# Two pairs of merge-gate tiles computed as two by two blocks with seven products

**Profiler page.** One profiled execution on the slowest core, in us unless ns is written; L12 is line 12 of the kernel. 1 busy time (PEld: TensorE's weight loads), 2 busy tenths in 40 slices (PEclk: granted clock), 3 DMA queues, 4 the chain that ended last, 5 costly groups with the idle time before them and its releaser, 6 DMA issues.

```text
span 2661.4 us, 36328 instructions
## 1 busy us (share of the span) xinstructions
PE 2612.6 (98%) x13644; PEld 2197.4 (83%) x13644; DVE 1295.8 (49%) x2731; ACT 1081.5 (41%) x2206; POOL 1011.5 (38%) x730
## 2 busy tenths in 40 slices
PE   9999999999999999999999999999999999999998
PEld 7788887888888888888887888788888888888887
DVE  5683468622444365533346825595234443655323
ACT  4594118602444525511226921294024444354111
POOL 3373426433433242233324734363343352412332
PEclk9999999999999999999999999999999999999999
DMA  6001110021121231112420011100211114111122
GB/s 197 16 9 38 50 36 21 2 71 41 44 55 44 63 100 31 40 40 68 141 64 10 9 48 48 41 8 21 60 43 44 48 44 113 48 40 31 50 107 91
DMA packets 201416, 138.02 MB, mean 52 GB/s; under 512 B 20968, under 2 KB 187496, under 8 KB 201208
## 3 DMA queue, kind: packets, MB, share of 16 engines
q1 hardware_dynamic: 186236, 129.14, 17.1%
q10 hardware_dynamic: 15008, 6.56, 0.9%
HBM read 120.77 MB, written 19.10 MB: 53 GB/s over the span
## 4 chain that ended last, share of the span: by engine, by line
PE 87%; ACT 7%; DVE 4%; issue 1%; POOL 1%; DMA 1%; ACTq 0%; POOLq 0%; DVEq 0%; SPq 0%
PE ps L985 25%; PE ps L948 10%; PE ps L950 10%; PE ps L949 10%; PE ps L1189 4%; PE ps L1051 3%; PE ps L1053 3%; PE ps L1052 3%; PE ps L1250 2%; PE ps L1162 2%; PE ps L1163 2%; PE ps L1174 2%; PE ps L1212 2%; ACT prob L1604 2%; ACT pt_slots L1749 1%
## 5 line engine op out<-in xcount | busy, mean ns | idle before, releaser
L2487 POOL CAST wh<-wraw 128x1024 fp32r<-128x1024 f32 (+3 forms) x148 | 166.4, 1124 | 1324.7 <-PE ps L985 633.1
L948 PE MATMUL ps<-xh,wh 128*128 128x512 f32 x1072 | 420.2, 392 | 2.2 <-ACT pt_split L1835 2.2
L950 PE MATMUL ps<-xh,wl 128*128 128x512 f32 x1072 | 417.5, 389 | 0.0
L949 PE MATMUL ps<-xl,wh 128*128 128x512 f32 x1072 | 417.1, 389 | 0.0
L2489 POOL TENSOR_TENSOR wl<-wraw,wh 128x1024 fp32r<-128x1024 f32 (+3 forms) x148 | 389.8, 2634 | 11.9
L985 PE MATMUL ps<-xh,wh 128*128 128x512 f32 x912 | 373.1, 409 | 2.6 <-DVE yl L2088 1.1
L985 PE MATMUL ps<-xh,wl 128*128 128x512 f32 x912 | 363.4, 399 | 0.0
L985 PE MATMUL ps<-xl,wh 128*128 128x512 f32 x912 | 362.7, 398 | 0.0
L1659 ACT ACTIVATE gs<-ps 128x512 f32<-128x512 f32 x96 | 57.0, 598 | 521.0 <-PE ps L950 517.7
L948 PEld LDWEIGHTS ps<-xh,wh 128*128 128x128 f32 x1072 | 201.3, 188 | 43.8 <-ACT pt_split L1835 3.0
L950 PEld LDWEIGHTS ps<-xh,wl 128*128 128x128 f32 x1072 | 201.2, 188 | 42.2
(11 more groups left out here) (310 smaller groups left out, 5337.9 us busy)
## 6 DMA issues: line engine op xcount, KB each, us to landing
wraw<-in_w_in_dram SPq DMA_DIRECT2D x128, 512.0 KB, 3.9
acc<-in_x_dram SPq DMA_DIRECT2D x16, 512.0 KB, 7.5
wraw<-in_w_branch_dram SPq DMA_DIRECT2D x64, 128.0 KB, 4.0
wraw<-in_w_out_dram SPq DMA_DIRECT2D x16, 512.0 KB, 3.6
dil_out<-cst ACTq DMA_DIRECT2D x96, 66.0 KB, 1.6
toep<-toep_row SPq DMA_DIRECT2D x16, 256.0 KB
xres<-acc SPq DMA_DIRECT2D x8, 512.0 KB, 2.6
acc<-xres SPq DMA_DIRECT2D x8, 512.0 KB, 7.6
```

What stands on the lines that cost most here:

```text
L948: pe.matmul(dst, ah, bh, start=i == 0, stop=False)
L949: pe.matmul(dst, ah, bl, start=False, stop=False)
L950: last = pe.matmul(dst, al, bh, start=False, stop=i == len(ks) - 1)
L2487: inc(pool.tensor_copy(high, raw), w_hi[l])
```

**Old kernel.**

- median of three runs: 2663.66 us
- the profiled execution: 2663.23 us
- its span in the profile: 2661.4 us
- TensorE matmul busy: 2612.6 us (98%)
- VectorE busy: 1295.8 us (49%)
- ScalarE busy: 1081.5 us (41%)
- GpSimd busy: 1011.5 us (38%)
- TensorE's share of the chain that ended last: 87%
- mean granted TensorE clock: 0.997

**Task.**

```python
for l in range(2):
    xn = rms_norm(x, norm_g[l])                      # 1024 tokens x 1024
    ..., gate_path, merge_logits = split(xn @ w_in[l])
    y_a, y_b, y_c, y_d = four attentions             # 256 wide each
    y = concat([y_a, y_b, y_c, y_d]) * silu(gate_path)
    branch = einsum("bsnc,ncd->bsnd", y.reshape(b, s, 4, 256), w_branch[l])
    gates = sigmoid(merge_logits.reshape(b, s, 4, 1024))
    x = x + sum(gates * branch, axis=2) @ w_out[l]
return rms_norm(x, final_norm_g)
```

**Change tried.** For the second attention, channel tiles 4 to 7 are taken in pairs. A pair's gate product is a two by two block product: the blocks of the left factor are one channel tile by one half of the input channels (A11, A12, A21, A22), those of the right factor are one half of the input channels by one half of the tokens (B11 to B22). Strassen's scheme, in Winograd's form, forms the four result blocks from seven products: four sums of weight blocks (GpSimd), four sums of input blocks (T1 to T4, formed once per layer by VectorE and GpSimd, high parts copied by ScalarE, rests by VectorE), and sums of the products in PSUM and `sig` (ScalarE and VectorE). A block product is 12 matmuls. GpSimd splits seven 512-column operands per pair and the two tiles' rows on their own, in place of two tiles of 1280 columns. Memory is borrowed from `att`, `bk_plain`, `prob`, `ptsb`, `rope_b`, `rows_buf` and `biasb`; since T4 lies in `biasb`, the bias loads of the dilated attention wait for the last block, and its first two weight tiles are issued ahead of them. Three groups of semaphores become one counter each for both layers.

```diff
+        BLOCK_BANKS = ((4, 5, 0, 1, 2), (3, 0, 2, 5, 4))
+        BLOCK_SLOTS = (0, 1, 2, 3, 0, 1, 2, 3, 0, 1, 0, 1, 2, 3)
...
@@ block.sync
+                for t in dil_passes[0]["tiles"][:2]:
+                    load_tile(t)
                 sp.wait_ge(toep_stored, 16 * (T5_HEADS + 1))
+                sp.wait_ge(block_done, (l + 1) * BLOCKS)
                 load_bias(0)
                 load_bias(1)
...
@@ block.tensor
+                    def block(i, dst, xs, first=True):
+
+                        i += OPERANDS * pair
+                        pe.wait_ge(block_split, l * BLOCKS + i + 1)
+                        buffer, ks = block_operand(i, t0)
+                        for k in range(4):
+                            (ah, al), (bh, bl) = (w[:, buffer, ks.start + k, :] for w in (wh, wl)), xs[k]
+                            pe.matmul(dst, ah, bh, start=first and k == 0, stop=False, skip_group_check=True)
+                            pe.matmul(dst, ah, bl, start=False, stop=False, skip_group_check=True)
+                            ins = pe.matmul(dst, al, bh, start=False, stop=k == 3, skip_group_check=True)
+                        inc(ins, block_done)
...
+                    block(0, a, given(0, 0))
+                    pe.wait_ge(t_made, made + 12)
...
+                    block(1, b, summed(T2))
+                    pe.wait_ge(t_made, made + 14)
...
+                    block(2, c, summed(T3))
+                    pe.wait_ge(block_copied, (l + 1) * T_COPIES + 2 * l + pair + 1)
+                    block(3, a, given(1, 0), False)
+                    rows(0, t0, 0)
+                    pe.wait_ge(t_made, made + 8)
...
+                    block(4, d, summed(T1))
+                    pe.wait_ge(t_made, made + 15)
+                    block(5, e, summed(T4))
+                    rows(1, t0 + 1, 1)
+                    pe.wait_ge(block_added, PAIR_SUMS * (2 * l + pair) + 1)
+                    block(6, d, given(1, 1), False)
+                    rows(2, t0 + 1, 0)
+                    rows(3, t0, 1)
...
@@ block.scalar, in the attention's steps and the merge
+                            if n == BLOCKED and s == u1 + 1:
+                                t_copied(T1, 3)
+                            if n == BLOCKED and s == u1 + 2:
+                                t_copied(T2, 5)
...
+                        if n == BLOCKED and i == 6:
+                            t_copied(T3, 10)
+                        if n == BLOCKED and i == 7:
+                            t_copied(T4, 11)
...
@@ block.vector, in the attention's steps and the merge
+                            if s == u1 + 1:
+                                t_first_parts()
                             if begun(s - 4):
                                 pair_added((s - 4) // 2)
                             if begun(s - 2):
                                 rest_part(s - 2, 0)
+                            if s == u1 + 1:
+                                t_first()
...
+                            if s == u1 + 2:
+                                t_second()
...
+                        if n == BLOCKED and i == 4:
+                            t_third_low()
+                            t_rests(T1, 1)
+                        if n == BLOCKED and i == 5:
+                            t_third()
+                        if n == BLOCKED and i == 6:
+                            t_fourth()
+                            t_rests(T2, 2)
+                        if n == BLOCKED and i == 7:
+                            t_rests(T3, 4)
+                            t_rests(T4, 5)
...
+                        step(dve.tensor_tensor(sig[:, 0, :], b, sig[:, 0, :], ALU.add))
+                        dve.wait_ge(block_done, done + 3)
+                        step(dve.tensor_tensor(sig[:, 1, :], c, sig[:, 0, :], ALU.add))
+                        merged_block(0, c0, 0, 3)
...
@@ block.gpsimd
+                    def operand(i, raw):
...
+                        high, rest = wh[:, buffer, ks, :], wl[:, buffer, ks, :]
+                        settled(pool.tensor_copy(high, raw))
+                        inc(pool.tensor_tensor(rest, raw, high.bitcast(F32), ALU.subtract), block_split)
...
+                    pool.wait_ge(raw_in[t0 % 2], 16 * loads_by(t0, l))
+                    pool.wait_ge(raw_in[t1 % 2], 16 * loads_by(t1, l))
+                    operand(0, a11)
+                    split_before = l * BLOCKS + pair * OPERANDS
+                    settled(pool.tensor_tensor(w_sum, a21, a22, ALU.add))
+                    settled(pool.tensor_tensor(a21, a11, a21, ALU.subtract))
+                    pool.wait_ge(block_split, split_before + 1)
+                    settled(pool.tensor_tensor(a11, w_sum, a11, ALU.subtract))
+                    operand(1, a11)
+                    operand(2, a21)
+                    pool.wait_ge(block_split, split_before + 3)
+                    settled(pool.tensor_tensor(a21, a12, a11, ALU.subtract))
+                    operand(3, a12)
+                    inc(rows(t0), w_split[l])
+                    operand(4, w_sum)
+                    operand(5, a22)
+                    operand(6, a21)
+                    inc(rows(t1), w_split[l])
```

More of the change, by code:

```diff
@@ L206, in build @@
         aqT = aq_flat[:, :].rearrange("p (h s) -> p h s", h=HEADS)
+        bk_plain = lent("bk_plain", [P, 4 * S], F32)
+        bk_split = lent("bk_split", [P, 4 * S])
         bk_stack = sb("bk_stack", [P, 2, 2, S], F32R)
@@ L281, in build, with blocks @@
         fin_g = att[:, 0:D]
+        def blocks(a):
+            return a.rearrange("p (k t) -> p k t", t=HALF)
+        rope_flat = rope_b[:, :, :, :].rearrange("p t a c -> p (t a c)")
+        four = slice(0, 4)
+        T1, T2, T3, T4 = range(4)
+        t_rest = [(blocks(a), blocks(r)) for a, r in (
+            (att[:, 0:4 * HALF], att_split[:, 0:4 * HALF]),
+            (bk_plain[:, 4 * HALF:8 * HALF], bk_split[:, 4 * HALF:8 * HALF]),
+            (pt_wup[:, :], prob_split[:, 4 * HALF:8 * HALF]),
+            (prob_flat, prob_split[:, 0:4 * HALF]))]
+        t_high = [[(ks, blocks(a), blocks(r)) for ks, a, r in parts] for parts in (
+            [(four, att[:, 4 * HALF:8 * HALF], att_split[:, 4 * HALF:8 * HALF])],
+            [(four, bk_plain[:, 0:4 * HALF], bk_split[:, 0:4 * HALF])],
+            [(slice(0, 2), rope_flat, rope_split[:, :]),
+             (slice(2, 4), rows_buf[:, 0:2 * HALF], rows_split[:, 0:2 * HALF])],
+            [(four, bias_flat[:, 0:3 * HALF], bias_split[:, :])])]
+        w_sum = rows_buf[:, 2 * HALF:3 * HALF].rearrange("p (k c) -> p k c", k=4)
         squares = att[:, 2 * S:4 * S].rearrange("p (b n) -> p b n", b=2)
@@ L356, in build @@
         pair_gated = each_layer("pair_gated")
-        yn_set = each_layer("yn_set")
+        yn_set = sem("yn_set")
         dil_stored = [sem(f"dil_stored{k}") for k in range(4)]
         dil_in = [sem(f"dil_in{k}") for k in range(2)]
-        dil_diff = each_layer("dil_diff")
-        dil_exp = each_layer("dil_exp")
+        dil_diff = sem("dil_diff")
+        dil_exp = sem("dil_exp")
+        block_split = sem("block_split")
+        block_done = sem("block_done")
+        block_copied = sem("block_copied")
+        block_added = sem("block_added")
+        t_parted = sem("t_parted")
+        t_made = sem("t_made")
         yh_set = each_layer("yh_set")
@@ L724, in used @@
             signal, count = tile_used_at[t]
+            if signal is None:
+                return block_done, l * BLOCKS + count
             return signal[l], count
@@ L754, in fill_tokens, with block_operand @@
                     lambda bank: bank.rearrange("p (l c) -> p l c", c=r))
+        BLOCKED, BLOCKS_FROM = 1, 4
+        OPERANDS = 7
+        BLOCK_BANKS = ((4, 5, 0, 1, 2), (3, 0, 2, 5, 4))
+        BLOCK_SLOTS = (0, 1, 2, 3, 0, 1, 2, 3, 0, 1, 0, 1, 2, 3)
+        BLOCKS = len(BLOCK_SLOTS)
+        T_PARTS, T_STEPS, T_COPIES, PAIR_SUMS = 2, 15, 5, 3
+        block_tiles = branches[BLOCKED]["merge_tiles"][BLOCKS_FROM:]
+        def block_operand(i, pair_tile):
+            slot = BLOCK_SLOTS[i]
+            return (pair_tile + slot // 2) % 2, slice(4 * (slot % 2), 4 * (slot % 2) + 4)
+        for t, n in zip(block_tiles[-2:], (BLOCKS - 2, BLOCKS)):
+            tile_used_at[t] = None, n
+        tile_used_at[block_tiles[0]] = tile_used_at[block_tiles[1]]
         DIL_PER_SLOT = len(branches[2]["passes"]) * 8 // 4
@@ L895, in _ @@
                         load_bias(2)
-                    for t in p["tiles"]:
+                    for t in p["tiles"][0 if i else 2:]:
                         load_tile(t)
@@ L1265, in dense_attention, with block_pair, given, summed @@
                         pe.wait_ge(o_freed_dve[l], v["o_count"])
+                def block_pair(pair, t0, m0):
+                    a, b, c, d, e = (ps[:, bank, :] for bank in BLOCK_BANKS[pair])
+                    made = l * T_STEPS
+                    def given(part, half):
```

(174 more changed lines are left out.)

16 lines of the change are left out of this document (13 added, 3 removed).

**Predicted.** TensorE was taken to bound the kernel where the change acts: 10.8 us of matmuls removed, less 2 x 0.8 us for the attention's tail and GpSimd's slack, saves 9.2 us, about 2654.5 us, range 2652 to 2661.

**Effect.** The kernel needs nearly the same time, 0.27% more.

The changed kernel takes 2670.80 us, the median of ten runs (2668.81 to 2671.55), beside 2663.74 us for the kernel before on the same chip: a ratio of 1.0027, 95% interval 1.0018 to 1.0036. It is 7 us slower; the forecast was 9 us faster.

A forecast was written before the change was run, and what follows sets the result against it.

The forecast's parts named there:

- What was removed: TensorE's gate matmuls: 24 fewer per layer, 48 in all at 0.225 us, 10.8 us off the path that sets the end.
- The attention's tail: VectorE forms the first two token sums there, 5.6 us in idle times of 5.05 and 6.53; 0.3 us a layer charged.
- The later sums fall into the 5.38 us gaps: VectorE's remaining token sums fit its 5.38 us idle times between two products; no charge.
- the tight one: GpSimd's seven operands, four sums and two row sets: about 21 us a pair, against 24.3 us of TensorE's 108 matmuls.
- bad case: Small GpSimd steps cost half as much again, about 30 us a pair; TensorE waits some 12 us a layer; 2677 us.
- The slack of the second pair: Second pair starts only once its last tile lands, 3.9 us or more after first pair's last split; 0.5 us a layer.

**Why the prediction was wrong.**

**The main cause.** VectorE and GpSimd were set to work at the same time on operands in SBUF, and each held the other up. With VectorE's steps for the sums of input blocks (T1 to T4) in the merge kept in number, size and place, but one of their two sources taken from PSUM (so that the sums hold other numbers), the kernel took 2655.7 us instead of 2670.8. A 128x2048 step of VectorE went from 6.52 to 2.29 us and GpSimd's 128x512 weight sum from 3.23 to 1.30 us. That is 15 us for the contention, against a gain of 8 us that the scheme has without it (2655.7 beside 2663.8 us).

**What was removed: right.** The forecast was 48 matmuls at 0.225 us, 10.8 us. The matmul count fell by 48, and with the sums of input blocks left out the kernel took 2654.7 beside 2664.0 us, 9.4 us less.

**The attention's tail: the right outcome from a wrong count.** The forecast put two VectorE steps of at most 2.8 us into idle times of 5.05 and 6.53 us. There were five. Four took 2.27 to 2.29 us, and the fifth 4.38 us beside a GpSimd subtraction. They spread over three idle times, of which the forecast had listed two, and the steps behind them started where they had in the kernel before (514.27 for 514.43, 521.69 for 521.65). That there was room was luck.

**"The later sums fall into the 5.38 us gaps": the step that failed.** The forecast put VectorE's work for T1 to T4 inside the merge at nothing, without counting its steps, because VectorE stood idle 5.38 us between two products. Ten steps went there. Alone they would have fitted: with one source in PSUM they took 16.4 us in all (six of 1.21, four of about 2.29), and the merge's eighth product, the last before those of the blocks, came on time. Together with GpSimd they did not. From 533.55 us to the end of that product VectorE had no idle time, and the product came at 571.56 instead of 560.75 us, its time in the kernel before. The profile before had already shown the sign of it, in the merge of tiles 4 to 7 (a group with its count, busy us and mean ns; two rows of VectorE's timeline):

```profile
L2110 DVE TENSOR_TENSOR acc<-acc,gs 128x512 f32<-128x512 f32 x8 | 7.6, 955 | 0.3
...
560.75 0.69 DVE L2109 TENSOR_TENSOR gs<-ps,gs 128x512 f32<-128x512 f32 x1 [5.39 <-ACT gs L1659]
...
602.28 2.80 DVE L2110 TENSOR_TENSOR acc<-acc,gs 128x512 f32<-128x512 f32 x1
```

VectorE's addition with both sources in SBUF took 0.69 us seven times and 2.80 us once, beside a GpSimd subtraction that ran from 602.14 to 604.53 us, while the product from PSUM was 0.69 us throughout. I read past that spread.

**GpSimd "the tight one", with an operand at 1.9 us: the right place, the wrong price.** Alone, its steps cost what was forecast (0.61 + 1.30 us an operand, 1.3 to 1.7 a sum). In the changed kernel the same steps of the first pair took up to 2.6 us a cast and 3.2 us a sum, its work for that pair lasted 32.5 us without a pause where 21 was forecast, and the pair's second block product waited 1.5 us for its split. The forecast's bad case, small GpSimd steps half as dear again and 30 us a pair, named the engine and nearly the price of this first pair, but not the reason; the second pair, with VectorE's steps over, took about 23 us. The slack of the second pair was also a little smaller than reckoned: 1.1 to 1.2 us of wait for its second block product in the runs without contention, where 0.5 us a layer was charged.

**What was not in the sum: the clock.** Per layer the contention cost TensorE three pauses, 1.7 + 1.4 + 3.4 us in layer 0. Behind the third the granted clock stood at 1.2 GHz for some microseconds, a further 1.7 us in layer 0 and 2.9 us in layer 1. In layer 0 the matmuls left out saved 5.4 us, against 6.5 of pauses and 1.7 of clock: that is 2.8 of the 3.4 us by which its merge of tiles 4 to 7 became longer.

**Which wait was to blame.** The largest single wait, 3.3 us for ScalarE's copy of the first block product, was not the cause. With that copy freed from the wait for VectorE's last product the kernel still took 2671.0 us: GpSimd's split was due only 1.2 us earlier, and a new wait of 1.6 us came up at the second pair. With GpSimd's two steps for T3 and T4 left out but VectorE's kept, the kernel took 2661.3 us; with VectorE's left out but GpSimd's kept, 2655.0 us. So VectorE's SBUF steps disturb GpSimd's weight operands even without the two long steps.

The Trainium skill, "SBUF — State Buffer", section "Who interferes with whom", states that a VectorE instruction with two inputs in SBUF contends with a GpSimd instruction that reads SBUF, and that one with at most one SBUF input does not, outside the two-port modes, which it says `tensor_tensor` does not have. The same page of the Trainium skill, section "Summary: rules for kernel authors", states that the second of the two to issue waits until the first has finished. The traces here agree. With one source in PSUM the step is 2.29 us beside a running GpSimd step; with both in SBUF the step begun at 538.58 ended 2.15 us after GpSimd's, about its own undisturbed 2.28 us.

Left open: the 1.1 us wait at the second pair. With one source in PSUM, GpSimd stood idle 4.56 us before that pair, whose last weights were requested at 575.04 us, and its seven steps up to the split for the second block product then took 9.2 us (579.57 to 588.80). No run took the two apart.

**What to carry to other kernels.**

Before work is laid into the idle time of VectorE, look at what GpSimd does in that time and where the operands lie. Here two SBUF sources against a GpSimd step turned 2.28 us into 6.52 for a 128x2048 step and 0.69 into 4.38 for a 128x512 addition, and GpSimd lost time as well. A recorded duration that varies for one shape (0.69 to 2.80 us for the same addition before the change) is the sign of it; the trace books it as busy time, not as idle. And when a wait that ends last is weakened, ask which others fall due within a microsecond or two of it.

**What the runs showed of the hardware that was not expected.**

- VectorE and GpSimd take turns on SBUF rather than share it: VectorE's 2.28 us step lasted 6.52 us (538.58 to 545.10), 4.37 of them until GpSimd's step ended; GpSimd's next, 5.05 us undisturbed, lasted 6.67 us. Products from PSUM stayed at 0.68 to 0.69 us all the while.
- TensorE's granted clock fell to 1.2 GHz at the end of a wait of 3.3 us that followed two of 1.5 and 1.2 us. It fell as well after waits of 1.5, 1.2 and 2.2 us with ScalarE's copy freed, and after one of 3.4 us in layer 1 with VectorE's steps alone. It did not fall at the single waits of 1.1 us in the run with PSUM sources, nor at one of 2.5 us in layer 0 with VectorE's steps alone. In the changed kernel the way back to 2.4 GHz took about 4 us of matmuls in layer 0 and 6 us in layer 1.
